# Encoder layer: feed-forward projection in seven block products, scans on two sets of buffers, second feed-forward in two passes

### What does this kernel compute?

```python
def layer(x, mem, l):
    x = LN(alpha*x + 0.5*swiglu(x, ffn1_w_in, ffn1_w_out))
    x = LN(alpha*x + token_mix(x, ...))     # GLA heads and RWKV-7 heads, both directions
    x = LN(alpha*x + memory_attn(x, mem))   # 4 heads into 256 memory tokens
    x = LN(alpha*x + 0.5*swiglu(x, ffn2_w_in, ffn2_w_out))

def swiglu(x, w_in, w_out):                 # x: T x 1024, w_in: 1024 x 5632, w_out: 2816 x 1024
    gate, up = split(x @ w_in, 2)
    return (silu(gate) * up) @ w_out

# RWKV-7, each head and direction, a state S of 64 x 64:
S = S*w_t + (S @ -kk_t)[..., None]*(kk_t*a_t) + v_t[..., None]*k_t ;  y_t = S @ r_t
```

### What was edited?

1. First feed-forward: `x @ w_in` is cut in 2x2 blocks (halves of the 1,024 tokens, halves of the 1,024 inputs, gate and up) and made of seven block products instead of eight (P_11 to P_4), with sums of weight blocks and of token blocks on VectorE. An output tile's products are then 7 x 4 x 3 of 512 columns instead of 8 x 4 x 3; the products with `w_out` stay 48.
2. RWKV and GLA scans: the 13 other chunks use both sets of buffers; in the RWKV scan two of them are raised together, and the second one's state follows the first's inside the step (10 steps instead of 16). Half of the row copies go from ScalarE to GpSimd; the level-0 identity product becomes a ScalarE copy; most `keep_busy` calls in the RWKV scan go. The memory projection is spread over 24 turns within the first six pair steps.
3. RWKV input: operands are stored in a layout that is contiguous for each partition, in two tensors; the wait for the store is moved into the GLA input; the four output-gate tiles move from the GLA input to the end of the RWKV input.
4. Second feed-forward: all 22 hidden tiles first, then the 8 output tiles, high and low hidden part side by side (384 columns) as in the input pass.
5. First weight tiles of a linear phase or of the second feed-forward are split inside the stage ahead. Norms: gain and 1/sigma in one operation, bias later, and products that nobody reads (`fillers`). Attention: both token tiles have buffers of their own.

```diff
-                for j, (w, x) in enumerate(((wi_h, xh), (wi_h, xl), (wi_l, xh))):
-                    for c, (t0, tn) in enumerate(TOKEN_CHUNKS):
-                        mm = pe.matmul(ps[:, at + c * BANK:at + c * BANK + tn], w[:, f % 2, cols], x[:, k, t0:t0 + tn],
+            def multiply(f, i, ks=range(HALF_K)):
+                out, start = {P_11: (Z(f), True), P_12: (Y1, True), P_6: (Z(f), False), P_5: (Y2, True), P_7: (Z(f), False),
+                              P_3: (Y2, False) if f else (P3_ALONE, True), P_4: (Z(f), False)}[i]
+                for k in ks:
+                    for j, (w, x) in enumerate(((w_h, x_h), (w_h, x_l), (w_l, x_h))):
+                        mm = pe.matmul(out, w[:, i, k * P:(k + 1) * P], x[:, i, k], start=(start and k == 0 and j == 0),
+                                       stop=(k == HALF_K - 1 and j == 2), skip_group_check=True)
...
+            def sums(f):
+                tt(f32(P_5), raw_in[:, A21], raw_in[:, A22], ALU.add).then_inc(s_made, 1)
+                tt(f32(P_6), f32(P_5), raw_in[:, A11], ALU.subtract).then_inc(s_made, 1)
+                tt(raw_in[:, A12], raw_in[:, A12], f32(P_6), ALU.subtract).then_inc(s_made, 1)
+            def last_sum(f):
+                tt(w_f[:, P_7], raw_in[:, A11], raw_in[:, A21], ALU.subtract).then_inc(s_made, 1)
+            def add_c11(f):
+                tt(hid[:, 0], hid[:, 0], Y1, ALU.add).then_inc(c11_made, 1)
+            def add_c22(f):
+                tt(other[:], other[:], Z(f), ALU.add).then_inc(c22_made, 1)
+            def add_c12(f):
+                tt(hid[:, 1], hid[:, 1], Y2, ALU.add).then_inc(c12_made, 1)
...
+            for f in range(2, FT):
+                accumulate(f - 1, expanded(f, P_11))
+                add_c11(f)
+                accumulate(f - 1, expanded(f, P_12))
+                accumulate(f - 1, expanded(f, P_6))
+                if f + 1 < FT:
+                    low_weight(f + 1, P_11)
+                    low_weight(f + 1, P_12)
+                    sums(f + 1)
...
 (RWKV input)
-                rows = pack_d[:, :, t].rearrange("c p w -> p c w")
+                pack_rows, kk_b_rows = (ap[t] for ap in pack_d)
-                sp.dma_start(rows[:, :, 0:KK_COL], pack[:]).then_inc(stored, 16)
+                sp.dma_start(pack_rows, pack[:]).then_inc(stored, 16)
...
-            store(3)
-            sp.wait_ge(stored, 64)
...
 (RWKV scan, TensorE)
-                if more:
-                    keep_busy(busy("solve", n))
+            for n in range(PREFIX):
+                m, after = n + 1, paired(n)
+                score_b(m)
+                solve(n, 0)
+                raise_level(m, 0)
+                state(n, 0)
+                score_k(m)
+                for level in range(1, 5):
+                    for j, g in memory.turn(4 * n + level - 1):
+                        memory.products(pe, j, g)
+                    raise_level(m, level)
+                    if after and level == 1:
+                        right_side(n, 1)
+                    if after and level == 2:
+                        solve(n, 1)
+                    if after and level == 3:
+                        state(n, 1)
...
 (second feed-forward, TensorE)
-            project(0)
-            for f in range(1, FT):
-                project(f)
-                expand(f - 1)
-            expand(FT - 1)
+            for f in range(FT):
+                project(f)
+            for n in range(PIECES):
+                expand(n)
...
+                for j in range(HALF_F):
+                    f, at = first + j, slice(j * P, (j + 1) * P)
+                    pe.matmul(out_ps(o), w_h[:, at], all_hid[:, f].rearrange("p h t -> p (h t)"), start=(f == 0), stop=(f == FT - 1), skip_group_check=True)
+                    mm = pe.matmul(out_ps(o)[:, 0:W], w_l[:, at], all_hid[:, f, 0], start=False, stop=(f == FT - 1), skip_group_check=True)
...
-            linear_phase(nc, "mixout", mix_tiles, x, "add", resid, scale=ALPHA)
-            norm_phase(nc, "ln2", resid, mean_ones, vecs, VEC["ln_mix_g"], VEC["ln_mix_b"], 1, W, xh=xh, xl=xl, starts=o_tiles.start)
-            linear_phase(nc, "wq", q_tiles, x, "keep", q)
+            linear_phase(nc, "mixout", mix_split, x, "add", resid, scale=ALPHA, ahead=1)
+            norm_phase(nc, "ln2", resid, mean_ones, vecs, VEC["ln_mix_g"], VEC["ln_mix_b"], 1, W, xh=xh, xl=xl, starts=o_tiles.start, fillers=(6, 28), ahead=q_split)
+            linear_phase(nc, "wq", q_split, x, "keep", q, unbiased=(resid, vecs, VEC["ln_mix_b"]))
```

More of the change, by code:

```diff
@@ L220, in _ @@
[L220 to L223, removed]
+            for i in (P_11, P_12, P_3):
+                ready(0, i)
+            for k in range(HALF_K):
+                for i in (P_11, P_12, P_3):
+                    pe.wait_ge(x_split, 2 * k + (1 if i == P_11 else 2))
+                    multiply(0, i, (k,))
+            for i in T_ORDER:
+                ready(0, i)
+                for k in range(HALF_K):
+                    pe.wait_ge(t_split, nth_piece(i, k))
+                    multiply(0, i, (k,))
@@ new lines, in high_t, with scale @@
+            def high_t(i, k):
+                act.wait_ge(t_made, 4 * k + T_ORDER.index(i) + 1)
+                nc.scalar.copy(x_h[:, i, k], x_f[:, i, k]).then_inc(t_high, 1)
+            def scale(c, h):
+                rows = acc[:, h * HALF_K:(h + 1) * HALF_K, (first, second)[c]]
+                nc.scalar.activation(rows, rows, ACT.Copy, scale=2 * ALPHA).then_inc(scaled, 1)
+            for i in FIRST_ORDER:
+                high_weight(0, i)
+            high_x(0)
+            for k in range(1, HALF_K):
+                high_x(k)
+                high_t(P_5, k - 1)
@@ new lines, in _ @@
+            high_t(P_5, HALF_K - 1)
+            copy_z(0, 0)
+            for k in range(HALF_K):
+                high_t(P_6, k)
+            for k in range(HALF_K):
+                high_t(P_7, k)
+            copy_y(0)
+            for k in range(HALF_K):
+                high_t(P_4, k)
+            copy_z(0, 1)
+            high_weight(1, P_11)
+            high_weight(1, P_12)
+            activate(0, 0)
+            act.wait_ge(t_made, 4 * HALF_K)
+            act.wait_ge(x_split, 2 * HALF_K)
@@ new lines, in accumulate @@
+            def accumulate(f, es):
+                for e in es:
+                    if f < 0:
+                        return
+                    o, c = out_of(e)
+                    n = OUTS * f + e
+                    dve.wait_ge(out_done, n + 1)
+                    if f == 0:
+                        dve.wait_ge(scaled, 2 * (1 - c) + o // HALF_K + 1)
+                    at = (4 + n % RING) * BANK
+                    cols = (first, second)[c]
+                    tt(acc[:, o, cols], acc[:, o, cols], ps[:, at:at + HALF_T], ALU.add).then_inc(added, 1)
@@ new lines, in _ @@
+            low_weight(0, P_11)
+            low_weight(0, P_12)
+            sums(0)
+            last_sum(0)
+            for i in FIRST_ORDER[2:]:
+                low_weight(0, i)
+            for k in range(HALF_K):
+                low_x(k)
+                token_sums(k)
+            add_c11(0)
+            for k in range(HALF_K):
+                low_t(P_6, k)
+            for k in range(HALF_K):
+                low_t(P_7, k)
+            low_t(P_4, 0)
+            low_t(P_4, 1)
+            add_c22(0)
@@ new lines, in _, with expanded, norm_phase @@
+            accumulate(FT - 1, range(OUTS))
+def expanded(f, i):
+    return (EXPANDED_LATE if f == 1 else EXPANDED)[i] if f else ()
+EXPANDED_LATE = {P_11: (), P_12: (), P_6: (), P_5: tuple(range(5)), P_7: tuple(range(5, 10)), P_3: tuple(range(10, 16)), P_4: ()}
+EXPANDED = {P_11: (0, 1), P_12: (2, 3, 4), P_6: (5, 6, 7), P_5: (8, 9, 10), P_7: (11, 12, 13), P_3: (14, 15), P_4: ()}
+def norm_phase(nc, tag, acc, ones, vecs, gain, bias, steps, width, scale=1.0, xh=None, xl=None,
+               out=None, ends=None, resid=None, eps=LN_EPS, starts=None, fillers=(0, 0), ahead=None):
@@ L332, in norm_phase, with half, fill, group_sums @@
+        MEAN_PARTS, VAR_PARTS, MEAN, VAR = (ps[:, b * BANK:b * BANK + width] for b in (6, 0, 2, 5))
         block = ctx.enter_context(nc.Block())
+        g_of, b_of = (lambda k: vecs[:, gain + k:gain + k + 1]), (lambda k: vecs[:, bias + k:bias + k + 1])
         def tok(s):
             return slice(s * width, (s + 1) * width)
+        def half(h):
+            return slice(h * HALF, (h + 1) * HALF)
         @block.tensor
         def _(pe):
-            def group_sums(out, src):
-                for k in range(KT):
-                    g = k % GROUPS
-                    mm = pe.matmul(out[g * RW:(g + 1) * RW], ones[:, 0:RW], src[:, k], start=(k < GROUPS), stop=(k >= KT - GROUPS))
+            def fill(count):
+                for _ in range(count):
+                    pe.matmul(ps[:, 7 * BANK:7 * BANK + P], ones[:], ones[:], start=True, stop=True)
+            def group_sums(out, src, h):
+                for g in range(HALF):
```

(151 more changed lines are left out.)

1608 lines of the change are left out of this document (963 added, 645 removed).

### What does the profiler show before the change?

How to read it: one execution, slowest core, us unless ns; L and a number is a source line. 1 busy time by engine, 2 the same in 40 slices (tenths; PEclk the granted TensorE clock), 3 DMA queues, 4 the chain that set the end, 5 groups by cost and what they waited for, 6 DMA issues and landing times. The chain is left out here.

```text
span 1921.9 us, 29809 instructions; the slowest of 8 cores (1893.8 to 1921.9 us)
## 1 busy us (share of the span) xinstructions
PE 1691.5 (88%) x12673; PEld 1402.8 (73%) x12673; DVE 1007.7 (52%) x1564; ACT 593.7 (31%) x974; POOL 77.4 (4%) x135
## 2 busy tenths in 40 slices
PE   7999999999999996598784997699999974768996
PEld 5888888888888883486563885577777754668995
DVE  5454545555555547665454244455564435447774
ACT  4111111111121203433332433444444433335442
POOL 0000000000000000000000013111112100000000
PEclk9999999999999997687886999799999997878998
DMA  5101010101010100218986120312221025114650
GB/s 178 66 33 66 33 66 33 66 33 66 33 66 33 44 1 23 54 33 92 92 79 94 39 72 1 110 52 72 87 79 57 2 82 185 67 66 166 229 198 17
DMA packets 45160, 137.89 MB, mean 72 GB/s; under 512 B 3426, under 2 KB 21090, under 8 KB 39268
## 3 DMA queue, kind: packets, MB, share of 16 engines
q1 hardware_dynamic: 45028, 135.98, 25.9%
HBM read 124.66 MB, written 11.30 MB: 71 GB/s over the span
## 5 line engine op out<-in xcount | busy, mean ns | idle before, releaser
L278 DVE TENSOR_TENSOR main_acc<-main_acc,ffn_psum 128x512 f32<-128x512 f32 x352 | 240.8, 688 | 303.9 <-PE ffn_psum L198 303.4
L186 PE MATMUL ffn_psum<-x_xh,ffn_wi_h 128*128 128x512 f32 x704 | 217.8, 391 | 13.4 <-DVE x_xl L292 13.4
L186 PE MATMUL ffn_psum<-x_xl,ffn_wi_h 128*128 128x512 f32 x704 | 217.6, 390 | 0.0
L186 PE MATMUL ffn_psum<-x_xh,ffn_wi_l 128*128 128x512 f32 x704 | 217.6, 390 | 0.0
L244 ACT CAST ffn_hid_h<-ffn_hid 128x1024 fp32r<-128x1024 f32 x22 | 23.2, 1053 | 475.9 <-DVE ffn_hid L284 475.9
L186 PEld LDWEIGHTS ffn_psum<-x_xh,ffn_wi_h 128*128 128x128 f32 x704 | 132.6, 189 | 41.1 <-issue 13.6
L186 PEld LDWEIGHTS ffn_psum<-x_xl,ffn_wi_h 128*128 128x128 f32 x704 | 132.7, 189 | 27.7
L186 PEld LDWEIGHTS ffn_psum<-x_xh,ffn_wi_l 128*128 128x128 f32 x704 | 132.7, 188 | 27.7
L1663 PE MATMUL rws_psum<-mem_mh 128*128 128x512 f32 x431 | 137.5, 429 | 11.7 <-PEq L108 11.7
L198 PE MATMUL ffn_psum<-ffn_hid_h,ffn_wo_h 128*128 128x512 f32 x352 | 137.9, 392 | 4.2 <-DVE ffn_hid_l L286 4.2
L198 PE MATMUL ffn_psum<-ffn_hid_l,ffn_wo_h 128*128 128x512 f32 x352 | 137.9, 392 | 0.0
(11 more groups left out here) (421 smaller groups left out, 3295.0 us busy)
## 6 DMA issues: line engine op xcount, KB each, us to landing
ffn_raw_in<-ffn_w_in_dram SPq DMA_DIRECT2D x22, 1024.0 KB, 7.2
x_raw<-mix_w_in_dram SPq DMA_DIRECT2D x27, 512.0 KB, 4.3
main_acc<-ffn_w_in_dram SPq DMA_DIRECT2D x12, 1024.0 KB, 5.3
rws_pack<-pack SPq DMA_DIRECT2D x19, 642.0 KB, 5.3
ffn_raw_out<-ffn_w_out_dram SPq DMA_DIRECT2D x22, 512.0 KB, 5.0
window_second<-ffn_w_in_dram SPq DMA_DIRECT2D x10, 1024.0 KB, 4.9
main_acc<-ca_w_kv_dram SPq DMA_DIRECT2D x16, 512.0 KB, 3.9
pack<-rin_pack SPq DMA_DIRECT2D x4, 1544.0 KB, 20.9
```

Of the source, the lines that this page charges most:

```text
L186: mm = pe.matmul(ps[:, at + c * BANK:at + c * BANK + tn], w[:, f % 2, cols], x[:, k, t0:t0 + tn], start=(k == 0 and j == 0), stop=(k == KT ...
L278: nc.vector.tensor_tensor(acc[:, o, t0:t0 + tn], acc[:, o, t0:t0 + tn], ps[:, at:at + tn], ALU.add).then_inc(added, 1)
```

### How fast was the old version?

| what | value |
|---|---|
| time, median of 3 runs (lowest, highest) | 1926.29 us (1920.64, 2106.8) |
| span of the profiled execution, slowest core | 1921.9 us (cores 1893.8 to 1921.9) |
| mean granted TensorE clock, that core | 0.925 |
| busy: TensorE products, weight loads | 1691.5 us (88%), 1402.8 us (73%) |
| busy: VectorE, ScalarE, GpSimd | 1007.7 us, 593.7 us, 77.4 us |
| products of 512 columns in the first feed-forward | 3 x 704 + 3 x 352 |
| one 128x512 addition on VectorE (L278) | 688 ns |
| store of the RWKV operands (`pack<-rin_pack`), issue to landing | 20.9 us |
| products of `keep_busy` in the RWKV scan (L1663) | 431 |

### What happened to the run time?

Change in run time: -13.6%.

The kernel after takes 1661.01 us (median of 4 runs, 1656.4 to 1663.03), the kernel before 1923.47 us in the same job; the ratio is 0.8635 (95% interval 0.8581 to 0.8688), some 262 us less. The spans of the profiled executions went from 1921.9 to 1656.9 us. In some executions the cores of one die ran at a lower granted clock than the others; such executions count in the medians but not in the ratios, so a ratio here can differ from the quotient of two medians.

The account below looks back on a forecast made before the run. The prediction took the kernel as a row of stages, with TensorE the limit in the first feed-forward and weight loads pacing the second; gains of 45 + 85 + 33 + 17 + 35 + 12 = 227 us gave about 1705 us, range 1655 to 1770.

Parts of the forecast that it names:

- First feed-forward: First stage: 264 products of 0.223 us saved, 59 us, less 14 us, so 45 us gained; TensorE stays the limit.
- The 14 us allowed: First feed-forward: 14 us set aside for the first tile's delay by sums and splits of token blocks, and for stalls.
- RWKV scan: RWKV scan: pair and own steps 27 us each, 258 us against some 345, so 85 us gained; the least certain term.
- The 15 us for the start: RWKV scan: 15 us counted ahead of nine steps of 27 us, in its 258 us.
- Input stages: Between the input stages: TensorE's 16.8 us wait behind the store goes, gate tiles fill earlier holes; 33 us gained.
- GLA scan and memory norm: GLA scan and memory norm: 14 us gained together.
- first norm: First norm: 3 us gained.
- Small stages: Seven borders: splitting ahead, shorter norm chains, parallel attention tiles and fillers save some 5 us each, 35 us.
- Second feed-forward: Second feed-forward, paced by weight loads: 352 of 1,232 products and loads go, wide ones take longer; 12 us gained.
- The strongest way to the other side: Scan clock falls without fillers, pair steps take 35 us, VectorE holds up block products: about 1970 us; chance of slower 0.01.

### Why was the prediction right, and what in it was wrong?

The change makes the kernel 262 us faster (1923.47 to 1661.01 us); the prediction was 1705 us, in a range of 1655 to 1770. The main cause of the measured gain is the RWKV scan, 112 of the 265 us between the two profiled spans. Some 70 us of that are not the new order of chunks: with nothing but the unread products dropped from its steps, the kernel before got some 76 us faster (ratio 0.9603), and the scan's part behind its first inverse fell from 333.4 to 259.7 us; the change brought it to 219.4. Next come the input stages, 53 us, most of it by the new layout of the stored operands, and the seven block products, 52 us in their stage.

- **First feed-forward, 45 us forecast: 51.9 us measured.** The mechanism was right. TensorE is busy throughout (112 products in 25 us), VectorE at 76% does not hold it up, and the 264 products saved, of 0.223 us, give 59 us, of which some 7 us are lost in the first tiles (first product at 16.52 us instead of 13.4, and two gaps of 2 us behind VectorE's splits). The 14 us allowed were too many. With the old feed-forward put back into the new kernel the stage was 51 us longer and the kernel some 61 us (42 to 79 by the intervals): on half of the cores the stage behind it then ran at a granted clock of 0.81, 13 us longer. The sum had no term for such a stretch; no run shows that the feed-forward causes it.
- **RWKV scan, 85 us forecast: 112 us. The largest miss, and the step that failed is the length of the new steps.** The prediction set both a pair step (two of the other chunks raised together) and an own step (the core's own chunks) at 27 us, nine of them 243 us. From the first inverse to the next stage the kernel after takes 219.4 us: six pair steps 149.2 (24.9 each, not 162 in all), three own steps 63.5 (not 81), and 6.7 us behind the last inverse. The 15 us for the start were too few, 28.5 measured, but the kernel before has a like start (26.7 us), so that hardly changes the gain; the scan before, put at 345 us, takes 360.1. The reasons were off too. The prediction saw unread products as a cost in the own steps only. TensorE was full in both (199.30 of 200 us in one-chunk steps, 64.00 of 64 in own ones). Without unread products a one-chunk step takes 15.7 us instead of 18.5 and an own step 21 to 22 us instead of 35. Two single steps without fillers take 31.4 us: pairing itself is worth about 39 us over six steps, not the 59 us that 12 x 18.4 less 6 x 27 gives. With the products dropped in the own steps alone, the kernel before was 34 us faster.
- **Input stages, 33 us forecast: 53 us. The step that failed is the place of the wait.** It counted that the 16.8 us at the stage's end go in full and took the rest for the moved gate tiles. Of the wait at the end 8.0 us are left. VectorE waited for the stored buffer inside the stage too, 44.7 us in three places, and the waits came from the layout: with the layout alone changed, the RWKV input fell from 226-247 us to 184 us on the six cores at full clock (197 and 198 on the two at 0.81), and the kernel before was some 33 us faster. The gate tiles then add 10 us there and take 9 us off the GLA input. On the slowest core those 9 us are spent again, by a clock of 0.81 in the GLA input (96.4 us, against 87.2 us at 1.00).
- **GLA scan and memory norm, 14 us forecast: 10.6 us; first norm, 3 us: 3.1 us.** The 10.6 us are those of the slowest core, whose granted clock is 0.75 to 0.79 there; on the six cores without a stretch at 0.81 the two stages take 54 to 56 us instead of 73 to 75, a gain of 17 us or more.
- **Small stages (finish, three linear phases, attention, two norms), 35 us forecast: 23 us.** The size of 5 us for each of seven borders was too large: attention gained 7.5 us, the two norms 3.4 and 5.6, the finish stage 4.4, and the three linear phases 2.1 us together (one of them got 1.5 us longer). Without the fillers of norms and finish the stretch up to the second feed-forward's end takes some 5 us longer; the other parts of the term were not tried one by one.
- **Second feed-forward, 12 us forecast: 9.8 us.** Weight loads still fill it (25.00 of 25 us), as forecast. But the count was wrong: not 352 but 176 of the 1,232 products and loads go, since the output tiles have 352 instead of 528 and the input tiles the same 704. The 1,056 left come at 0.140 us each (178 in 25 us) instead of 0.126 (198 in 25 us). That the term came out near is luck in part: twice the true number was taken off, and the wide products were allowed to take that much longer.
- **The strongest way to the other side, a kernel of about 1970 us,** needed the clock to fall without fillers and VectorE to hold up the block products. Neither came: the granted clock is 1.00 in the pair steps and 0.97 over the whole scan of the new kernel, where its own products keep TensorE busy for 90% of the time.

The terms add up to 227 us, 38 us short of the gain of 265. The scan (27 us), the input stages (20) and the first feed-forward (7) were put too low, the small stages (12), the GLA scan (3) and the second feed-forward (2) too high. So the total is nearer than its parts, by luck. The GLA scan, the attention and the second feed-forward had no run of their own; their figures are stage times, and which part of the change gave them is not shown.

### What carries over to other kernels?

An engine that is busy all the time is not shown to be needed all the time: subtract the instructions whose result nobody reads before taking a step's length for that of its chain, and try the kernel with them dropped in each place by itself. A wait for a buffer that is being stored can hide behind an engine that is off the critical path; ask the trace what the first writer of each stored buffer waited for, and compare the time to landing of a strided store with that of a load of equal size. The stretch in which the clock is lower sits on other cores, and in another stage, from one profile to the next, so compare stages on cores with the same granted clock.

### What did the runs show of the hardware?

Besides 1.00 (2.4 GHz) and 0.50 (1.2 GHz), cores show a granted clock of 0.81 for 60 to 160 us. Mostly it comes behind a stretch at half clock, and on neighbouring pairs of cores: in the kernel before on cores 0, 1, 6 and 7 in the RWKV input (0.81 from 820 to 880 us, 1.00 on core 3 in the same code), in the kernel after on cores 2 and 3 in the GLA input. It costs 9 to 14 us in such a stage. In the profile of the kernel before without unread products in the scan's steps it came on all four cores of one die (4 to 7), from 24 us on in the first feed-forward, with no stretch at half clock ahead of it, and ended at about 180 us under the same load. Core 4 there, in two stretches of 120 us:

```profile
40.00:160.00 120.00, 120.00 (x458) 99.88 (x458) 54.01 (x63) 16.22 (x14) 0.00 (x0) 0.81 0.11 41
200.00:320.00 120.00, 120.00 (x531) 99.41 (x530) 62.24 (x77) 14.85 (x13) 0.00 (x0) 1.00 0.11 42
```

TensorE is busy throughout in both and issues 458 products in the one and 531 in the other; the stage took 21 to 23 us longer on that die. In the profiles of the kernel before and of the kernel after, all eight cores worked through the same stage for 700 us without any stretch at 0.81.

The Trainium skill ("TensorE: Matmul & The Clock Gate", section "Seeing it yourself") tells of a limiter that takes the whole die to 13/16 of the clock soon after a third core of it starts dense products, and holds it while the load lasts. The level agrees, 13/16 being 0.81, and so does the whole die in the rows above. The pairs within a die, the feed-forward at 1.00 on all eight cores and the return to 1.00 under the same load do not, and here the measurement decides. In the three profiles with seven block products no core had it in the RWKV input; in the five with the old feed-forward two or more of the eight did. Why is open.
